# Attention: normalisation on GpSimd, the transposed tile in two halves, and the transposes one step later

## The chip, the core and the metric

One core of a Trainium2 chip runs the whole program in one launch. Its engines are TensorE (PE; its weight loads are PEld), VectorE (DVE), ScalarE (ACT), GpSimd (POOL) and SyncE (SP, which issues the weight loads from memory). Each has its own queue and works through it in order; between engines there are only semaphores. The metric is the device time of one execution in microseconds (us), median of several runs.

## The reference

Two layers of a transformer backbone over 512 latent tokens and 256 context tokens, width 1024. The change lies in the attention of each layer: 8 query heads of 64 share 2 key and value heads.

```python
def one_block(qi):
    s = jnp.einsum('bqhgd,bshd->bhgqs', qi, k).astype(jnp.float32)
    p = jax.nn.softmax(s, axis=-1).astype(v.dtype)
    return jnp.einsum('bhgqs,bshd->bqhgd', p, v)
```

In layer 0 the latent queries see all 768 keys and the context queries the 256 keys of the context. Layer 1, the last, needs only the latent queries. Around attention stand a pooling mixer, a convolution of 31 taps, gates, an output projection and a SwiGLU network.

## The kernel before

Every weight tile is split into a high and a low part of fp32r, and so is each activation, so that a product is three matmuls (high by high, high by low, low by high). SyncE loads weight slabs, ScalarE rounds them (`w_h`), GpSimd subtracts to get `w_l` (`split_run`), TensorE multiplies. A ring of four slabs is filled ahead of attention and not touched in it.

Attention is a loop over *tiles* (`units`): one head and 128 queries by 768 keys (large), or in layer 0 for the context 256 queries by 256 keys (small, 512 columns in all). Layer 0 has 40 tiles, every fifth of them small; layer 1 has 32 large ones. A tile goes through these stages:

- TensorE `scores` (L726) into one of two score regions of PSUM (A[0], A[1], two banks each);
- VectorE: row maximum (L1585, to `unit_stats`), negated and scaled (L1589);
- ScalarE: exponential with the row sum beside it (L1075), into one of two rows of `probs`;
- VectorE: reciprocal of the sum (L1596), normalisation of the row (L1599);
- TensorE `transposes` (L736, against the identity in `const`): 128x128 each, six or four a tile, into the one transposed region B, which is two banks of PSUM;
- ScalarE: copy of B as the high part, `pt0h` or `pt1h` (L1086);
- VectorE: B minus that copy as the low part, `pt0l` or `pt1l` (L1605), which also frees B;
- TensorE `values` (L757), nine matmuls a step, out to `o_raw` by ScalarE (L1063).

Each of the engines has its own Python loop over a step number u, and its queue is what that loop writes down. Before the change these loops do in step u: TensorE scores u+1, transposes u-1, values of tile u-2 or before; ScalarE exponential u, copy u-1; VectorE maximum u, negation u, reciprocal and normalisation u-1, subtraction u-2. `seen(...)` in a wait names the instruction that must have ended; `up(...)` gives an instruction its name. `t1`, `t2`, `t3` are scratch rows of 800 columns; `t2` is not used in attention before the change. The loops are written by hand; nothing reorders them.

Of the kernel before, what the change touches and what calls it, by code (L numbers as in the profile page):

```python
# [120 lines left out]
def build(nc, io, known):  # L121
# [33 lines left out]
    with ctx:  # L155
# [107 lines left out]
        def lo_of(ly):  # L263

            return 0 if ly == 0 else CTX
# [56 lines left out]
        def by_key_tile(ap, unit):  # L322
# [3 lines left out]
            return ap.rearrange("p (r k q) -> p k r q", k=CTX // P, q=P)  # L326

        def key_rows(ap, unit):
# [90 lines left out]
        def _(pool):  # L419
# [52 lines left out]


            split_run(0, 2)
            for k in range(1, KT, 2):
# [4 lines left out]
            for ly in range(LAYERS):  # L480
                lo = lo_of(ly)
                for j in range(KT):
# [26 lines left out]
        def _(pe):  # L509
# [146 lines left out]
            for ly in range(LAYERS):  # L656
# [74 lines left out]
                def transposes(u):  # L731
                    h, q0, nk, q, nq, b = us[u]
                    take("B", "pt", ly, u)
                    pe.wait_ge(*seen("normed", ly, u))
                    for k in range(nk * q_tiles(us[u]) // P):
                        ins = nc.tensor.transpose(at(B, k * P, (k + 1) * P), pr[:, u % 2, k * P:(k + 1) * P], ident)  # L736
                    ins.then_inc(*pe_done.up("pt", ly, u))

                def values(u, part, parts):
# [6 lines left out]
                    if part == 0:  # L746
# [3 lines left out]

                        pe.wait_ge(*seen("free", "pt", ly, u))
                    ph, pl = pt(b)
# [128 lines left out]
        def _(act):  # L881
# [113 lines left out]
            for ly in range(LAYERS):  # L995
# [70 lines left out]
                plan = value_steps(us)  # L1066
                for u in range(len(us) + 3):
                    if u < len(us):
                        h, q0, nk, q, nq, b = us[u]
                        act.wait_ge(*seen("negmax", ly, u))  # L1070
                        if u >= 2:
                            act.wait_ge(*seen("pt", ly, u - 2))
                        n, c = q_tiles(us[u]), 2 * (u % 8)
                        for r in range(n):
                            nc.scalar.activation(pr[:, u % 2, r * nk:(r + 1) * nk],  # L1075
                                                 at(A[u % 2], r * nk, (r + 1) * nk), ACT.Exp,
                                                 bias=ust[:, 1, c + r:c + r + 1], scale=q_scale(us[u])[:, r:r + 1],
                                                 accum_out=ust[:, 2, c + r:c + r + 1]).then_inc(
                                *(act_out.up("free", "scores", ly, u) if r == n - 1 else act_out.up()))
                    if 1 <= u <= len(us):  # L1080
                        h, q0, nk, q, nq, b = us[u - 1]
                        act.wait_ge(*seen("pt", ly, u - 1))
                        if q == 0 and b >= 4:
                            act.wait_ge(*seen("pv", ly, b - 4))
                        ph = pt(b)[0]
                        nc.scalar.activation(key_rows(ph, us[u - 1]),  # L1086
                                             by_key_tile(at(B, 0, nk * q_tiles(us[u - 1])), us[u - 1]),
                                             ACT.Copy).then_inc(*act_hi.up("pth", ly, u - 1))
                    for v, part, parts in plan.get(u - 1, ()):
                        if part == parts - 1:  # L1090
# [195 lines left out]
        def _(dve):  # L1286
# [235 lines left out]
            for ly in range(LAYERS):  # L1522
# [57 lines left out]
                for u in range(len(us) + 2):  # L1580
# [11 lines left out]
                    if 1 <= u <= len(us):  # L1592
                        h, q0, nk, q, nq, b = us[u - 1]
                        n, c = q_tiles(us[u - 1]), 2 * ((u - 1) % 8)
                        dve.wait_ge(*seen("free", "scores", ly, u - 1))
                        link(v.reciprocal(ust[:, 3, c:c + n], ust[:, 2, c:c + n]), dve_tmp)  # L1596
                        for r in range(n):
                            p_r = pr[:, (u - 1) % 2, r * nk:(r + 1) * nk]
                            v.tensor_scalar(p_r, p_r, ust[:, 3, c + r:c + r + 1], None, ALU.mult).then_inc(  # L1599
                                *(dve_tmp.up("normed", ly, u - 1) if r == n - 1 else dve_tmp.up()))  # L1600
                    if u >= 2:
                        h, q0, nk, q, nq, b = us[u - 2]
                        dve.wait_ge(*seen("pth", ly, u - 2))
                        ph, pl = pt(b)
                        v.tensor_tensor(key_rows(pl, us[u - 2]),  # L1605
                                        by_key_tile(at(B, 0, nk * q_tiles(us[u - 2])), us[u - 2]),
                                        key_rows(ph, us[u - 2]), ALU.subtract).then_inc(
                            *dve_lo.up("free", "pt", ly, u - 2))
                for j in range(BR):
# [369 lines left out]
```

## Time and profile before

| | |
|---|---|
| median of 3 runs | 2245.8 us (2245.16 to 2245.82) |
| profiled execution | 2242.06 us, its span 2240.3 us |
| busy in the span: PE, PEld, DVE, ACT, POOL | 2134.7, 1807.4, 1337.7, 794.9, 783.3 us |
| mean granted TensorE clock | 0.982 of 2.4 GHz |

The profile is of one execution. A row of the timeline gives start, duration, engine, line, operation, output<-input with shapes, the number of instructions merged, and in brackets the idle time before it and who ended it. A row of windows gives the stretch, its length, the busy time and count of PE, PEld, DVE, ACT and POOL, then the granted clock as a share of full speed, the share of DMA and GB/s. A row of waits gives the total time waited, how many times, and the longest. Ends of matmuls are modelled, so of TensorE start times are the safer reading.

### The profile page before, as it was taken

To read this page: it belongs to the slowest core of one execution; us is meant where nothing else is said; L and a number is where in the kernel's file an instruction comes from. 1 tells how busy PE (TensorE), PEld (TensorE's weight loads), DVE (VectorE), ACT (ScalarE), POOL (GpSimd) and SP (SyncE) were. 2 spreads that over 40 slices of the span, in tenths; PEclk is the share of its full clock that TensorE was granted. 3 is DMA by queue.
4 is the path that set the end of the run, shared out by engine and by line. 5 is a ranking of instruction groups with operands and counts; after the bars stand their busy time and mean duration, and the time that the engine had idled before them with its cause. 6 is when DMAs were issued, how large, how long until landed. Compare 5 with 4: busy or idle time off the path is not lost.

```text
span 2240.3 us, 27947 instructions
## 1 busy us (share of the span) xinstructions
PE 2134.7 (95%) x11302; PEld 1807.4 (81%) x11302; DVE 1337.7 (60%) x1812; ACT 794.9 (35%) x1154; POOL 783.3 (35%) x359
## 2 busy tenths in 40 slices
PE   6889899999999999999999987899999999999997
PEld 6777788888888888888888876677867877888885
DVE  6459899856774587847616674798954353101113
ACT  2446711142324522223212344572234344222223
POOL 3220023232334433423323345103444555444442
PEclk9999999999999999999999989999999999999998
DMA  7110012123344134534323221102222332323321
GB/s 295 38 47 1 1 52 70 43 88 112 105 159 151 58 119 134 187 101 135 105 85 111 94 95 66 48 1 66 88 78 90 108 123 82 97 94 95 94 85 66
DMA packets 63200, 205.24 MB, mean 92 GB/s; under 512 B 7136, under 2 KB 8288, under 8 KB 62816
## 3 DMA queue, kind: packets, MB, share of 16 engines
q1 hardware_dynamic: 57744, 190.87, 26.2%
q10 hardware_dynamic: 5328, 12.59, 1.5%
q8 instruction: 90, 1.47, 0.3%
q14 instruction: 38, 0.31, 0.0%
HBM read 197.79 MB, written 5.64 MB: 91 GB/s over the span
## 4 chain that ended last, share of the span: by engine, by line
PE 78%; DVE 17%; ACT 2%; issue 1%; DMA 1%; POOL 1%; ACTq 0%; DVEq 0%
PE ps L529 70%; DVE conv_acc L1624 3%; DVE ps L1624 2%; DVE unit_stats L1585 2%; PE ps L555 2%; DVE pt1l L1605 1%; DVE probs L1599 1%; DVE pt0l L1605 1%; PE ps L736 1%; PE ps L592 1%; PE ps L573 1%; PE ps L613 1%; PE ps L583 1%; PE ps L757 1%; PE ps L600 1%
## 5 line engine op out<-in xcount | busy, mean ns | idle before, releaser
L425 POOL TENSOR_TENSOR w_l<-w_raw,w_h 128x1024 fp32r<-128x1024 f32 (+3 forms) x296 | 683.7, 2314 | 1305.7 <-ACT w_h L893 1305.4
L529 PE MATMUL ps<-h_h,w_h 128*128 128x512 f32 (+1 forms) x1296 | 430.4, 372 | 5.9 <-ACT t L1145 4.2
L529 PE MATMUL ps<-h_l,w_h 128*128 128x512 f32 (+1 forms) x1296 | 426.1, 369 | 0.0
L529 PE MATMUL ps<-h_h,w_l 128*128 128x512 f32 (+1 forms) x1296 | 425.3, 368 | 0.0
L893 ACT ACTIVATE w_h<-w_raw 128x1024 fp32r<-128x1024 f32 (+3 forms) x296 | 280.5, 950 | 212.2 <-PE ps L529 148.6
L529 PEld LDWEIGHTS ps<-h_h,w_h 128*128 128x128 f32 x1296 | 244.8, 190 | 55.8 <-ACT t L1145 6.6
L529 PEld LDWEIGHTS ps<-h_h,w_l 128*128 128x128 f32 x1296 | 245.7, 190 | 43.6
L529 PEld LDWEIGHTS ps<-h_l,w_h 128*128 128x128 f32 x1296 | 245.4, 189 | 42.9 <-issue 1.2
L1485 DVE CUSTOM_DVE_ANT_0 ps<-ada_raw,c_row 128x1024 f32<-128x1024 f32 x160 | 268.4, 1677 | 9.1 <-DMA ada_raw<-in_ada 4.1
L529 PE MATMUL ps<-f_h,w_h 128*128 128x258 f32 (+1 forms) x672 | 173.1, 339 | 0.9 <-DVE t L1810 0.9
L529 PE MATMUL ps<-f_h,w_l 128*128 128x258 f32 (+1 forms) x672 | 173.5, 340 | 0.0
L529 PE MATMUL ps<-f_l,w_h 128*128 128x258 f32 (+1 forms) x672 | 172.4, 338 | 0.0
L529 PE MATMUL ps<-mid_h,w_l 128*128 128x512 f32 (+1 forms) x528 | 160.7, 359 | 0.0
L529 PE MATMUL ps<-mid_h,w_h 128*128 128x512 f32 (+1 forms) x528 | 160.0, 357 | 0.1
L529 PE MATMUL ps<-mid_l,w_h 128*128 128x512 f32 (+1 forms) x528 | 159.1, 355 | 0.0
L1624 DVE SCALAR_TENSOR_TENSOR ps<-conv_in,vec,ps 128x512 f32<-128x512 f32 (+1 forms) x180 | 143.8, 845 | 2.1
L529 PEld LDWEIGHTS ps<-f_h,w_h 128*128 128x128 f32 x672 | 127.5, 190 | 16.1 <-DVE t L1810 1.2
L529 PEld LDWEIGHTS ps<-f_l,w_h 128*128 128x128 f32 x672 | 127.1, 189 | 14.6
L529 PEld LDWEIGHTS ps<-f_h,w_l 128*128 128x128 f32 x672 | 127.0, 189 | 14.6
L529 PEld LDWEIGHTS ps<-mid_h,w_h 128*128 128x128 f32 x528 | 99.4, 188 | 16.2 <-DVE acc L1835 0.4
L529 PEld LDWEIGHTS ps<-mid_l,w_h 128*128 128x128 f32 x528 | 99.2, 188 | 15.5
L529 PEld LDWEIGHTS ps<-mid_h,w_l 128*128 128x128 f32 x528 | 99.2, 188 | 14.7
(236 smaller groups left out, 3222.6 us busy)
## 6 DMA issues: line engine op xcount, KB each, us to landing
w_raw<-in_w SPq DMA_DIRECT2D x222, 512.0 KB, 3.6
ada_raw<-in_ada SPq DMA_DIRECT2D x80, 512.0 KB, 3.6
w_raw<-in_w SPq DMA_DIRECT2D x50, 256.0 KB, 3.2
ada_first<-in_ada SPq DMA_DIRECT2D x16, 512.0 KB, 6.7
w_raw<-in_w SPq DMA_DIRECT2D x16, 384.0 KB, 3.1
x<-in_x ACTq DMA_DIRECT2D x8, 384.0 KB, 17.6
x_again<-in_x ACTq DMA_DIRECT2D x8, 384.0 KB, 7.7
x_between<-x SPq DMA_DIRECT2D x8, 384.0 KB, 2.3
```

Source lines behind the costliest of these rows:

```text
L425: nc.gpsimd.tensor_tensor(wl[:, s % RING, 0:n], raw[:, s % RAW, 0:n], wh[:, s % RING, 0:n], ALU.subtract).then_inc(split, 1)
L529: ins = nc.tensor.matmul(at(out, c0, c1), w[:, s % RING, b * P:(b + 1) * P], m[:, kt, first + c0:first + c1], start=(kt == 0 and n == 0), ...
L555: ins = nc.tensor.matmul(at(out, c0, c1), w[:, s % RING, b * P:(b + 1) * P], m[:, k, first + c0:first + c1], start=(i == 0 and n == 0), st ...
L573: ins = nc.tensor.matmul(DD[:, 2 * k:2 * k + 2], ada_first[:, n % ADA_SLOTS, b * P:(b + 1) * P], silu_c[:, b, :], start=(b == 0), stop=(b ...
L583: ins = nc.tensor.matmul(at(B if w == "B" else OD, c0, c1), mat, src(c0, c1), start=True, stop=True)
L592: ins = nc.tensor.matmul(token_sum(kind, TOK[kind] + t, 1), src[:, t * P:(t + 1) * P], ones[:, 0:1], start=start and first, stop=stop and ...
L600: ins = nc.tensor.matmul(token_sum("q", c, 2), src[:, t * P:(t + 1) * P], blk[:, 0:P:HD], start=True, stop=True)
L893: nc.scalar.activation(wh[:, n % RING, 0:nb * P], raw[:, n % RAW, 0:nb * P], ACT.Copy).then_inc(*rounded.up())
L1485: link(v.tensor_tensor_reduce(out=scratch, in0=tile, in1=c_row[:, s, :], scale=1.0, scalar=0.0, op0=ALU.mult, op1=ALU.add, accum_out=mod[: ...
L1585: link(v.reduce_max(ust[:, 0, c:c + n], at(A[u % 2], 0, n * nk).rearrange("p (r k) -> p r k", k=nk), AX.X), dve_tmp)
L1605: v.tensor_tensor(key_rows(pl, us[u - 2]), by_key_tile(at(B, 0, nk * q_tiles(us[u - 2])), us[u - 2]), key_rows(ph, us[u - 2]), ALU.subtrac ...
L1624: return v.scalar_tensor_tensor(out=taps_of(ly, j), in0=src, scalar=w, in1=taps_of(ly, j), op0=ALU.mult, op1=ALU.add)
```

## The change

GpSimd does the normalisation in a loop of its own (`probabilities`), behind the weight slabs that it splits before attention; VectorE keeps the reciprocal. Region B is treated as two halves, one bank each: six transposes become twice three (four twice two), with a semaphore after each half, and ScalarE's copy and VectorE's subtraction are two instructions each. TensorE transposes tile u-2 in step u in place of u-1, ScalarE copies u-2 in place of u-1, the values follow one step later; VectorE's subtraction stays at tile u-2. Three rows of probabilities go round (the two of `probs`, and `t2`).

```diff
+        def unit_probs(u):
+            return (pr[:, 0], pr[:, 1], t2)[u % 3]
+        def half_tiles(unit, part):
+            if q_tiles(unit) == 1:
+                return [3 * part + k for k in range(3)]
+            return [2 * part + k for k in range(2)]
+        def half_from(unit, part):
+            c = 2048 + 512 * part
+            return psf[:, c:c + P * len(half_tiles(unit, part))].rearrange("p (k q) -> p k q", q=P)
...
+            def probabilities(ly):
+                for u, (h, q0, nk, q, nq, b) in enumerate(units(ly)):
+                    n, c = q_tiles((h, q0, nk, q, nq, b)), 2 * (u % 8)
+                    pool.wait_ge(*seen("recip", ly, u))
+                    for r in range(n):
+                        p_r = unit_probs(u)[:, r * nk:(r + 1) * nk]
+                        nc.gpsimd.tensor_scalar(p_r, p_r, ust[:, 3, c + r:c + r + 1], None, ALU.mult).then_inc(
+                            *(pool_norm.up("normed", ly, u) if r == n - 1 else pool_norm.up()))
...
                 def transposes(u):
                     h, q0, nk, q, nq, b = us[u]
-                    take("B", "pt", ly, u)
                     pe.wait_ge(*seen("normed", ly, u))
-                    for k in range(nk * q_tiles(us[u]) // P):
-                        ins = nc.tensor.transpose(at(B, k * P, (k + 1) * P), pr[:, u % 2, k * P:(k + 1) * P], ident)
-                    ins.then_inc(*pe_done.up("pt", ly, u))
+                    if u == 0:
+                        take("B", "pt", ly, len(us) - 1, 1)
+                    for part in range(2):
+                        if u:
+                            pe.wait_ge(*seen("free", "pt", ly, u - 1, part))
...
+                        ins.then_inc(*pe_done.up("pt", ly, u, part))
...
-                for u in range(len(us) + 2):
+                for u in range(len(us) + 3):
                     if u + 1 < len(us):
                         scores(u + 1)
-                    if 1 <= u <= len(us):
-                        transposes(u - 1)
-                    for step in plan.get(u, ()):
+                    if 2 <= u <= len(us) + 1:
+                        transposes(u - 2)
+                    for step in plan.get(u - 1, ()):
                         values(*step)
...
-                        if u >= 2:
-                            act.wait_ge(*seen("pt", ly, u - 2))
+                        if u >= 3:
+                            act.wait_ge(*seen("pt", ly, u - 3, 1))
...
-                    if 1 <= u <= len(us):
-                        h, q0, nk, q, nq, b = us[u - 1]
-                        act.wait_ge(*seen("pt", ly, u - 1))
+                    if 2 <= u <= len(us) + 1:
+                        h, q0, nk, q, nq, b = us[u - 2]
...
+                        for part in range(2):
+                            act.wait_ge(*seen("pt", ly, u - 2, part))
+                            nc.scalar.activation(half_to(pt(b)[0], us[u - 2], part), half_from(us[u - 2], part),
+                                                 ACT.Copy).then_inc(*act_hi.up("pth", ly, u - 2, part))
...
-                        link(v.reciprocal(ust[:, 3, c:c + n], ust[:, 2, c:c + n]), dve_tmp)
-                        for r in range(n):
-                            p_r = pr[:, (u - 1) % 2, r * nk:(r + 1) * nk]
-                            v.tensor_scalar(p_r, p_r, ust[:, 3, c + r:c + r + 1], None, ALU.mult).then_inc(
-                                *(dve_tmp.up("normed", ly, u - 1) if r == n - 1 else dve_tmp.up()))
+                        v.reciprocal(ust[:, 3, c:c + n], ust[:, 2, c:c + n]).then_inc(*dve_tmp.up("recip", ly, u - 1))
...
                     if u >= 2:
                         h, q0, nk, q, nq, b = us[u - 2]
-                        dve.wait_ge(*seen("pth", ly, u - 2))
                         ph, pl = pt(b)
...
+                        for part in range(2):
+                            dve.wait_ge(*seen("pth", ly, u - 2, part))
+                            v.tensor_tensor(half_to(pl, us[u - 2], part), half_from(us[u - 2], part),
+                                            half_to(ph, us[u - 2], part), ALU.subtract).then_inc(
+                                *dve_lo.up("free", "pt", ly, u - 2, part))
```

ScalarE's queue at the end of attention in layer 1, before. L1075 is an exponential, L1086 the copy of a transposed tile, L1063 the way out of a result; the last exponential is that of tile 31.

```order
L1075 ACTIVATE probs,unit_stats<-ps,unit_stats,token_rs 128x768 [waits pe_done,dve_tmp]
L1086 ACTIVATE pt1h<-ps 128x6x128 [waits pe_done]
L1075 ACTIVATE probs,unit_stats<-ps,unit_stats,token_rs 128x768 [waits pe_done,dve_tmp]
L1086 ACTIVATE pt1h<-ps 128x6x128 [waits pe_done]
L1063 ACTIVATE o_raw<-ps 64x256 [waits pe_done]
L1086 ACTIVATE pt1h<-ps 128x6x128 [waits pe_done]
```

The same place after, with L1115, L1126 and L1103 for the three; `t` is the third row of probabilities.

```order
L1115 ACTIVATE probs,unit_stats<-ps,unit_stats,token_rs 128x768 [waits pe_done,dve_tmp]
L1126 ACTIVATE pt1h<-ps 128x3x128 [waits pe_done] x2
L1103 ACTIVATE o_raw<-ps 64x256 [waits pe_done]
L1115 ACTIVATE probs,unit_stats<-ps,unit_stats,token_rs 128x768 [waits pe_done,dve_tmp]
L1126 ACTIVATE pt1h<-ps 128x3x128 [waits pe_done] x4
L1103 ACTIVATE o_raw<-ps 64x256 [waits pe_done]
L1126 ACTIVATE pt1h<-ps 128x3x128 [waits pe_done] x2
L1103 ACTIVATE o_raw<-ps 64x256 [waits pe_done] x2
```

Before, one copy stands behind each exponential and is that of the tile before it. After, the two half copies behind each exponential belong to the tile two before it, so that behind the last exponential there are four of them ahead of one `o_raw` (tiles 29 and 30), and then two more (tile 31).

VectorE's queue at the last two maxima of layer 1, before: L1585 maximum, L1589 negation, L1596 reciprocal, L1599 normalisation, L1605 subtraction.

```order
L1585 TENSOR_REDUCE unit_stats<-ps 128x1 [waits pe_done]
L1589 SCALAR_TENSOR_TENSOR unit_stats<-unit_stats,token_rs 128x1 [waits dve_tmp]
L1596 RECIPROCAL unit_stats<-unit_stats 128x1 [waits act_out]
L1599 TENSOR_SCALAR probs<-probs,unit_stats 128x768 [waits dve_tmp]
L1605 TENSOR_TENSOR pt1l<-ps,pt1h 128x6x128 [waits act_hi]
L1585 TENSOR_REDUCE unit_stats<-ps 128x1 [waits pe_done]
L1589 SCALAR_TENSOR_TENSOR unit_stats<-unit_stats,token_rs 128x1 [waits dve_tmp]
L1596 RECIPROCAL unit_stats<-unit_stats 128x1 [waits act_out]
L1599 TENSOR_SCALAR probs<-probs,unit_stats 128x768 [waits dve_tmp]
L1605 TENSOR_TENSOR pt1l<-ps,pt1h 128x6x128 [waits act_hi]
```

And after (L1624, L1628, L1635, L1641).

```order
L1624 TENSOR_REDUCE unit_stats<-ps 128x1 [waits pe_done]
L1628 SCALAR_TENSOR_TENSOR unit_stats<-unit_stats,token_rs 128x1 [waits dve_tmp]
L1635 RECIPROCAL unit_stats<-unit_stats 128x1 [waits act_out]
L1641 TENSOR_TENSOR pt1l<-ps,pt1h 128x3x128 [waits act_hi] x2
L1624 TENSOR_REDUCE unit_stats<-ps 128x1 [waits pe_done]
L1628 SCALAR_TENSOR_TENSOR unit_stats<-unit_stats,token_rs 128x1 [waits dve_tmp]
L1635 RECIPROCAL unit_stats<-unit_stats 128x1 [waits act_out]
L1641 TENSOR_TENSOR pt1l<-ps,pt1h 128x3x128 [waits act_hi] x2
```

The normalisation is gone from the queue, and the subtraction, still that of tile u-2 in step u, is two instructions of three 128-column blocks, each with its own wait for ScalarE.

## Rows read from the trace of the kernel before

**Rows 1.** Stage windows: attention of each layer, then a steady stretch of layer 1.
```profile
156.70:274.50 117.80, 102.96 (x724) 86.94 (x725) 105.07 (x209) 80.17 (x161) 2.58 (x2) 0.96 0.03 10
1424.50:1521.60 97.10, 86.58 (x611) 71.89 (x612) 87.81 (x161) 63.86 (x114) 2.85 (x2) 0.98 0.04 12
1440.00:1500.00 60.00, 57.01 (x412) 47.49 (x411) 58.52 (x108) 42.60 (x77) 0.00 (x0) 1.00 0.00 1
```

**Rows 2.** Chain of waits, layer 1: start us, us, engine and tile.
```profile
1441.18 0.93 DVE unit_stats L1585
...
1442.14 0.16 DVE unit_stats L1589
1442.30 0.08 DVE unit_stats L1596
...
1442.41 0.62 DVE probs L1599
1443.03 0.93 DVE pt1l L1605
```

**Rows 3.** Timeline, VectorE, two row maxima three steps apart.
```profile
1441.15 0.96 DVE L1585 TENSOR_REDUCE unit_stats<-ps 128x1 f32<-128x768 f32 x1
...
1449.46 0.96 DVE L1585 TENSOR_REDUCE unit_stats<-ps 128x1 f32<-128x768 f32 x1
```

**Rows 4.** Who waited for whom, layer 1, 1440 to 1500 us.
```profile
ACT pt1h L1086 <- PE ps L736: 10.3, 12, 1.0
```

**Rows 5.** Timeline, start of attention in layer 1, VectorE and ScalarE.
```profile
1427.99 0.99 ACT L1075 ACTIVATE probs<-ps,unit_stats,token_rs 128x768 f32<-128x768 f32 x1 [2.57 <-DVE unit_stats L1589]
...
1428.78 0.16 DVE L1589 SCALAR_TENSOR_TENSOR unit_stats<-unit_stats,token_rs 128x1 f32<-128x1 f32 x1
...
1428.97 0.99 ACT L1075 ACTIVATE probs<-ps,unit_stats,token_rs 128x768 f32<-128x768 f32 x1
```

**Rows 6.** Timeline, end of layer 1: a copy and the subtraction behind it.
```profile
1514.20 0.81 ACT L1086 ACTIVATE pt1h<-ps 128x768 fp32r<-128x768 f32 x1 [0.99 <-PE ps L736]
...
1515.04 0.96 DVE L1605 TENSOR_TENSOR pt1l<-ps,pt1h 128x768 fp32r<-128x768 f32 x1 [0.98 <-ACT pt1h L1086]
```

**Rows 7.** Groups by shape in layer 0's attention: busy us, mean ns, idle before.
```profile
L1075 ACT ACTIVATE probs<-ps,unit_stats,token_rs 128x256 f32<-128x256 f32 x16 | 8.8, 557 | 0.1
...
L1086 ACT ACTIVATE pt0h<-ps 128x512 fp32r<-128x512 f32 x4 | 2.4, 598 | 3.1 <-PE ps L736 3.1
...
L1585 DVE TENSOR_REDUCE unit_stats<-ps 128x2 f32<-128x512 f32 x8 | 5.4, 680 | 0.0
...
L1605 DVE TENSOR_TENSOR pt0l<-ps,pt0h 128x512 fp32r<-128x512 f32 x4 | 2.7, 684 | 0.0
```

**Rows 8.** Timeline, VectorE, layer 0: from step 2 to step 39.
```profile
162.96 0.96 DVE L1585 TENSOR_REDUCE unit_stats<-ps 128x1 f32<-128x768 f32 x1 [0.89 <-PE ps L726]
...
266.91 0.96 DVE L1605 TENSOR_TENSOR pt1l<-ps,pt1h 128x768 fp32r<-128x768 f32 x1 [0.29 <-ACT pt1h L1086]
```

**Rows 9.** GpSimd by shape, whole kernel, operations over 128x768.
```profile
L425 POOL TENSOR_TENSOR w_l<-w_raw,w_h 128x768 fp32r<-128x768 f32 x16 | 30.5, 1907 | 50.5 <-ACT w_h L893 50.5
...
L431 POOL TENSOR_TENSOR norm_tmp<-norm_tmp 128x768 f32<-128x768 f32 x4 | 10.1, 2541 | 8.9 <-ACT norm_tmp L908 8.9
```

**Rows 10.** Timeline, TensorE, one step of layer 1.
```profile
1441.24 0.88 PE L736 MATMUL ps<-const,probs 128*128 128x128 f32 x6
...
1441.87 0.36 PE L757 MATMUL ps<-pt0h,v_h 128*64 128x256 f32 x1
...
1443.03 0.87 PE L726 MATMUL ps<-k_split,q_split 128*128 128x256 f32 x4
```

**Rows 11.** TensorE, 1.7 us windows, layer 0: length, busy (count), granted clock, DMA.
```profile
165.50:167.20 1.70, 1.10 (x10) 1.00 0.00 0
167.20:168.90 1.70, 0.28 (x4) 0.88 0.00 0
168.90:170.60 1.70, 1.70 (x8) 0.50 0.03 10
```

More of the change, by code:

```diff
@@ L326, in by_key_tile, with half_to @@
             return ap.rearrange("p (r k q) -> p k r q", k=CTX // P, q=P)
+        def unit_probs(u):
[7 more added lines that the diff above has]
+            return psf[:, c:c + P * len(half_tiles(unit, part))].rearrange("p (k q) -> p k q", q=P)
+        def half_to(ap, unit, part):
+            if q_tiles(unit) == 1:
+                return key_rows(ap, unit)[:, 3 * part:3 * part + 3, :]
+            return ap[:, 0:CTX // P, part * P:(part + 1) * P]
         def key_rows(ap, unit):
@@ L481, in _ @@
                 lo = lo_of(ly)
+                split_run(at_s, ly * SLABS + S_CONV + 1 + RING)
+                at_s = ly * SLABS + S_CONV + 1 + RING
+                probabilities(ly)
                 for j in range(KT):
@@ L732, in transposes @@
                     h, q0, nk, q, nq, b = us[u]
-                    take("B", "pt", ly, u)
                     pe.wait_ge(*seen("normed", ly, u))
-                    for k in range(nk * q_tiles(us[u]) // P):
-                        ins = nc.tensor.transpose(at(B, k * P, (k + 1) * P), pr[:, u % 2, k * P:(k + 1) * P], ident)
-                    ins.then_inc(*pe_done.up("pt", ly, u))
+                    if u == 0:
[3 more added lines that the diff above has]
+                            pe.wait_ge(*seen("free", "pt", ly, u - 1, part))
+                        for i, k in enumerate(half_tiles(us[u], part)):
+                            ins = nc.tensor.transpose(half_from(us[u], part)[:, i, :], unit_probs(u)[:, k * P:(k + 1) * P],
+                                                      ident)
+                        ins.then_inc(*pe_done.up("pt", ly, u, part))
                 def values(u, part, parts):
@@ L749, in values @@
                             pe.wait_ge(*seen("tile", ly, "v"))
-                        pe.wait_ge(*seen("free", "pt", ly, u))
+                        pe.wait_ge(*seen("free", "pt", ly, u, 1))
                     ph, pl = pt(b)
@@ L1066, in _ @@
                 plan = value_steps(us)
-                for u in range(len(us) + 3):
+                for u in range(len(us) + 4):
                     if u < len(us):
@@ L1079, in _ @@
                                 *(act_out.up("free", "scores", ly, u) if r == n - 1 else act_out.up()))
-                    if 1 <= u <= len(us):
-                        h, q0, nk, q, nq, b = us[u - 1]
-                        act.wait_ge(*seen("pt", ly, u - 1))
+                    if 2 <= u <= len(us) + 1:
+                        h, q0, nk, q, nq, b = us[u - 2]
                         if q == 0 and b >= 4:
                             act.wait_ge(*seen("pv", ly, b - 4))
[L1085 to L1089, printed above, removed]
+                        for part in range(2):
+                            act.wait_ge(*seen("pt", ly, u - 2, part))
+                            nc.scalar.activation(half_to(pt(b)[0], us[u - 2], part), half_from(us[u - 2], part),
+                                                 ACT.Copy).then_inc(*act_hi.up("pth", ly, u - 2, part))
+                    for v, part, parts in plan.get(u - 2, ()):
                         if part == parts - 1:
```

6 lines of the change are left out of this document (1 added, 5 removed).

## The prediction

> **What bounds the kernel now.** I first read the stage windows [rows 1]. TensorE carries most of the kernel, but in the two attention stages (117.8 and 97.1 us) another engine is the full one: in the steady 60 us of layer 1 VectorE is busy 58.52 us, ScalarE 42.60, GpSimd nothing. The chain of waits over that stretch [rows 2] names VectorE alone, in five pieces per step: row maximum 0.93 us, negated maximum 0.16, reciprocal 0.08, normalisation 0.62, subtraction for the low part 0.93. Two row maxima three steps apart start at 1441.15 and 1449.46 [rows 3], so a step takes 8.31 / 3 = 2.77 us. The waits [rows 4] show ScalarE with slack: its copies of the transposed tile waited 10.3 us in 12 steps for the transposes, which themselves waited for VectorE's subtraction to free the only transposed tile. Before the change, then, each step is one lap of VectorE's queue, and everything that it needs from ScalarE was finished a step earlier.
>
> **What the change removes.** The normalisation leaves VectorE: 0.62 us of the 2.77 [rows 2]. It runs on GpSimd, which is idle there [rows 1].
>
> **What the halves add.** The subtraction of a 128x768 tile takes 0.96 us [rows 6], of 128x512 0.684 [rows 7], so 0.27 per 256 columns; from the 0.93 that it holds the queue [rows 2] a half of 384 columns holds it 0.93 - 0.41 = 0.52 to 0.53 us. Two halves are 1.06, which is 0.13 more than before. ScalarE's copy: 0.81 [rows 6] against 0.598 [rows 7], so 0.49 for 384 columns and 0.38 for 256. VectorE's own work per step falls to 0.93 + 0.16 + 0.08 + 2 x 0.53 and some 0.04 of gaps = 2.27 us. By that count alone each step would gain 0.50 us. The Trainium skill ("Perfetto Trace Analysis", section Optimizing Scalar/DVE Operations) says that grouping work into larger operations helps a saturated engine, and that breaking it up helps one that is not saturated but makes others wait. The 0.13 above is what the first half of that rule costs here; by the second half the split would pay nothing as long as VectorE stays full. The sum below needs neither.
>
> **What the moved copy does.** Here the order of the queues decides. Before, ScalarE in step u does the exponential of tile u and then the copy of tile u-1; VectorE subtracts tile u-1 only in step u+1. After, ScalarE in step u does exponential u and then the copy of tile u-2, while VectorE subtracts tile u-2 in that same step u. The transposes moved back one step, and the copy with them, but the subtraction did not. The exponential stands ahead of the copy in ScalarE's queue and waits for VectorE's negated maximum of this very step. So the two engines now hand one chain to and fro, and none of it overlaps the next step, because the next row maximum stands behind the second subtraction in VectorE's queue. The lap for a 768-column tile:
> maximum to start of negated maximum, 1442.14 - 1441.15 = 0.99 [rows 2, 3];
> start of negated maximum to start of exponential, 1428.97 - 1428.78 = 0.19, taken as 0.20 [rows 5];
> exponential to the next operation on ScalarE, 1428.97 - 1427.99 = 0.98 [rows 5];
> copy of the first half 0.49 (above);
> copy's end to subtraction's start, 1515.04 - (1514.20 + 0.81) = 0.03 [rows 6];
> two halves of the subtraction, 0.53 each, back to back, since the second copy is ready 0.4 us after the first and the first subtraction holds VectorE for 0.53.
> Sum: 0.99 + 0.20 + 0.98 + 0.49 + 0.03 + 1.06 = 3.75 us, against 2.77: **0.98 us more per step**, although VectorE has 0.50 less to do. It will stand idle about 1.5 us per step, waiting for the copy.
>
> **Covers that I cost at nothing.** GpSimd: no row shows a multiplication by a per-partition scalar there. Below, VectorE's 0.62 [rows 2]; above, a 128x768 operation with two inputs, 1.91 us on average and 2.54 in the slowest group [rows 9]. I take 1.9, the plainer of the nearest rows, and keep 0.6 to 2.6. It starts some 1.2 us into step u+1, and its tile is copied only in step u+2, 2.2 us in; less the two transposes, over 3 us remain, and the lap of 3.75 leaves GpSimd room for one such operation. The Trainium skill ("GPSIMD Engine Reference", section Engine selection) has one-input work on GpSimd at roughly line rate, an estimate of under 1 us. It is hidden by either figure, so the step stays at 3.75. TensorE: transposes 0.63, values 1.16, scores at most 0.87 [rows 10], 2.66 us per lap of 3.75; the transposes of tile u-2 can run as soon as the halves of tile u-3 are subtracted, about two us ahead of the copy. The third row of probabilities lets an exponential wait for transposes three steps back instead of two; nothing waited there, so it is worth nothing.
>
> **The sum.** Layer 1: 32 tiles, of which steps 2 to 31 hold both a maximum and a subtraction: 30 x 0.98 = +29.4 us. Layer 0, steps 2 to 39: before, 162.96 to 266.91 + 0.96, 104.9 us [rows 8]. After, a large maximum and exponential 0.99 + 0.20 + 0.98 = 2.17, thirty times; a small one (context, 512 columns) 0.71 + 0.20 + two exponentials of 0.55 [rows 7] = 2.01, eight times; a large copy and subtraction 1.58, 31 times; a small one 0.38 + 0.03 + 2 x 0.40 = 1.21, seven times: 65.1 + 16.1 + 49.0 + 8.5 = 138.7. That is +33.8. The end of each layer, two tiles of transposes 0.88, copy 0.81 and subtraction 0.96 in a row [rows 6, 10], goes in halves that overlap, about 1.1 us less for each tile, and the slower normalisation shows there once: -2 per layer, -4. Sum 29.4 + 33.8 - 4 = +59 us. What follows attention starts later by that much and is otherwise the same: its first weight slabs lie ready before attention either way. The profiled execution took 2242.06 us (span 2240.3 and 1.8 around it), so 2301; the median of the three timed runs is 3.7 above it, 2245.8, so **about 2305 us**, 2.6% slower.
>
> **Rivals.**
> Faster: VectorE's lap alone decides and each step takes 2.27. Large steps 64 x 0.50 = 32 us and nearly nothing on the small ones, some 2213 us. For it speaks the whole chain of waits [rows 2], which is VectorE from end to end. It needs the copy of tile u-2 to be done when the negated maximum of step u is, 1.15 us into the step; that is so only if the copy does not stand behind exponential u, and the queue has it behind. The point of decision is the order of two instructions on ScalarE. 8%.
> No change: gain and loss cancel, the copy coming 1 us earlier than I have it, 2246 us. No row supports such a figure. 3%.
> TensorE's clock: it had 57.01 busy of 60 us [rows 1], and gets gaps. In layer 0 the granted clock stood at 1.00 (2.4 GHz) in 165.50 to 167.20, and after a window with 0.28 us busy of 1.7 it was at 0.50 (1.2 GHz) [rows 11]. At half the clock its 2.66 per step become up to 5.3, less what of it is drain, say 4.9, and it would be the bound. In all 68 steps that is 1.15 x 68 = +78, 2383 us; in a third of them +26, 2331. Against it: that fall came behind a stretch in which it hardly ran, and in the new lap its longest gap, between the values and the next scores, is about 1 us. 14%, at 2331.
> GpSimd: its multiplication takes longer than the lap of 3.75. The row with 2.54 us [rows 9] shows that such an operation can be stretched by 0.6 over its usual 1.9. If it stood still for all of a maximum and two halves, 0.93 + 1.06, it would take 3.9, and 0.15 x 68 = +10, 2315; at 4.5 us +51, 2356. In the Trainium skill ("Perfetto Trace Analysis", Optimizing Scalar/DVE Operations) GpSimd and VectorE share a read port of SBUF, so moving work between the two may not help; that is this rival, and no run here shows it yet. 5%.
> My forecast, the lap of 3.75: 70%. Its own range comes from the lap, 3.60 to 3.90, hence 2295 to 2315.
>
> **How the numbers follow.** A measurement of this kernel tells about 0.2%, 4.5 us, from no change. Slower by more: 70 + 14 + 5 = 89%; within: 3%; faster: 8%. The range reaches from a lap of 3.55 (2291) to the clock lost in a third to a half of the steps, **2290 to 2335**.
>
> **What would show it.** Row maxima of layer 1 start 3.75 us apart; in the waits VectorE's subtraction waits for ScalarE's copy, 1.5 us a step; ScalarE's copy no longer waits for the transposes; the chain alternates between VectorE and ScalarE; GpSimd's operations end long before their transposes. Wrong if VectorE is busy nine tenths of the stage (the copy was early), if the granted clock shows 0.5 in the steady part, or if the transposes wait for GpSimd.

## The result, and the profile after

| | before | after |
|---|---|---|
| median (range), 4 runs each | 2245.81 us (2245.16 to 2246.70) | 2295.60 us (2293.89 to 2298.93) |
| profiled execution, its span | 2242.06, 2240.3 us | 2293.89, 2292.1 us |
| attention, layer 0: first scores to first matmul behind | 156.67 to 273.94: 117.27 us | 155.86 to 300.99: 145.13 us |
| attention, layer 1 | 1424.53 to 1520.99: 96.46 us | 1451.19 to 1572.01: 120.82 us |

The changed kernel is slower: after over before is 1.0223, with a 95% interval of 1.0206 to 1.0241, which is +50 us on the medians. The two attention stages hold all of it: +27.86 and +24.36 are 52.2 us, and the spans of the two profiled executions differ by 51.8.

The stage windows of the changed kernel answer to [rows 1]; the third is again a steady 60 us of layer 1. The columns are length, then busy time and count of TensorE, its weight loads, VectorE, ScalarE and GpSimd, then granted clock, DMA share, GB/s.

```profile
155.90:307.20 151.30, 118.26 (x756) 90.84 (x757) 87.62 (x209) 85.55 (x206) 89.34 (x51) 0.98 0.03 8
1451.20:1574.00 122.80, 96.65 (x617) 74.75 (x618) 70.00 (x163) 66.47 (x148) 73.42 (x34) 0.97 0.03 10
1480.00:1540.00 60.00, 47.86 (x313) 36.12 (x312) 34.98 (x83) 33.78 (x77) 37.31 (x17) 1.00 0.00 1
```

In the third window no engine is full any more. VectorE had 58.52 of 60 us [rows 1] and has 34.98, ScalarE 33.78, GpSimd 37.31, TensorE 47.86. The stage got longer while every engine got idle time: that fits a chain that goes through several queues, and not a loaded engine. The chain of waits in that layer shows it, and answers to [rows 2] (start, length, engine and tile):

```profile
1464.11 0.88 DVE unit_stats L1624
...
1465.01 0.17 DVE unit_stats L1628
...
1465.23 0.86 issue
1466.10 0.19 ACT probs L1115
1466.29 0.39 ACT pt0h L1126
...
1466.70 1.02 DVE pt0l L1641 x2
1467.72 0.88 DVE unit_stats L1624
```

Before, five pieces of VectorE followed each other. Now VectorE (maximum, negation) hands to ScalarE (exponential, then the copy of an older tile that stands behind it), and ScalarE hands back (the subtraction of that tile), and only then comes the next maximum. The 0.86 called issue lies within the exponential, which runs from 1465.21 for 0.99. The VectorE timeline of the same step, which answers to [rows 3], has in brackets what an operation waited for:

```profile
1463.09 1.02 DVE L1641 TENSOR_TENSOR pt0l<-ps,pt0h 128x384 fp32r<-128x384 f32 x2 [1.46 <-ACT pt0h L1126]
1464.03 0.95 DVE L1624 TENSOR_REDUCE unit_stats<-ps 128x1 f32<-128x768 f32 x1
...
1466.70 1.02 DVE L1641 TENSOR_TENSOR pt0l<-ps,pt0h 128x384 fp32r<-128x384 f32 x2 [1.46 <-ACT pt0h L1126]
1467.64 0.95 DVE L1624 TENSOR_REDUCE unit_stats<-ps 128x1 f32<-128x768 f32 x1
```

Two maxima are 1467.64 - 1464.03 = 3.61 us apart, against 2.77 before, and VectorE stands still for 1.46 of it, each time for ScalarE's copy. Over 1440 to 1530 the waits say the same (us in total, times, longest); the copies' wait for the transposes of [rows 4] is gone from them:

```profile
DVE pt0l L1641 <- ACT pt0h L1126: 17.5, 12, 1.5
...
PEld ps L775 <- POOL probs L503: 9.8, 13, 1.0
```

The last row is one that the prediction had put among the signs of an error: the transposes do wait for GpSimd. The groups by shape in layer 0 show why (busy us, mean ns, idle before):

```profile
L503 POOL TENSOR_SCALAR probs<-probs,unit_stats 128x768 f32<-128x768 f32 x21 | 46.4, 2207 | 27.1 <-DVE unit_stats L1635 27.1
...
L1641 DVE TENSOR_TENSOR pt0l<-ps,pt0h 128x384 fp32r<-128x384 f32 x32 | 16.3, 552 | 23.8 <-ACT pt0h L1126 23.8
...
L1126 ACT ACTIVATE pt0h<-ps 128x384 fp32r<-128x384 f32 x32 | 13.8, 486 | 0.0
...
L503 POOL TENSOR_SCALAR probs<-probs,unit_stats 128x256 f32<-128x256 f32 x12 | 11.0, 928 | 8.1 <-DVE unit_stats L1635 8.1
```

The multiplication takes 2.207 us for 768 columns. That it costs nothing in the lap is read from one step of layer 0 (timeline, all engines):

```profile
163.46 2.21 POOL L503 TENSOR_SCALAR probs<-probs,unit_stats 128x768 f32<-128x768 f32 x1 [0.56 <-DVE unit_stats L1635]
...
165.72 0.87 PE L775 MATMUL ps<-const,probs 128*128 128x128 f32 x6 [0.52 <-POOL probs L503]
...
167.92 0.86 ACT L1126 ACTIVATE pt0h<-ps 128x384 fp32r<-128x384 f32 x2
```

GpSimd ends at 165.67, the transposes run from 165.72 to 166.59, and the copy of their tile starts at 167.92: 1.33 us of slack are left.

### The profile page after: what moved, and what is told of

It reads as the page before. It is cut to its first block, busy times and chain, and to the rows that moved or that the text cites. A ratio compares the mean times of both kernels' runs of the same rounds, so it can differ in the third digit from the quotient of the medians.

```text
span 2292.1 us, 28089 instructions
## 1 busy us (share of the span) xinstructions
PE 2153.9 (94%) x11302; PEld 1808.6 (79%) x11302; DVE 1300.9 (57%) x1804; ACT 797.5 (35%) x1226; POOL 941.3 (41%) x439
## 4 chain that ended last, share of the span: by engine, by line
PE 75%; DVE 16%; ACT 4%; issue 4%; DMA 1%; POOL 1%; ACTq 0%; DVEq 0%
PE ps L564 68%; DVE conv_acc L1659 3%; DVE unit_stats L1624 3%; DVE ps L1659 2%; PE ps L590 2%; DVE pt0l L1641 2%; DVE pt1l L1641 1%; PE ps L648 1%; PE ps L608 1%; PE ps L627 1%; ACT probs L1115 1%; PE ps L618 1%; DVE unit_stats L1628 1%; ACT pt0h L1126 1%; ACT pt1h L1126 1%
## 5 line engine op out<-in xcount | busy, mean ns | idle before, releaser
L503 POOL TENSOR_SCALAR probs<-probs,unit_stats 128x768 f32<-128x768 f32 (+1 forms) x55 | 105.9, 1928 | 63.7 <-DVE unit_stats L1635 63.7
```

The lines of the kernel that those rows point to most:

```text
L503: nc.gpsimd.tensor_scalar(p_r, p_r, ust[:, 3, c + r:c + r + 1], None, ALU.mult).then_inc(*(pool_norm.up("normed", ly, u) if r == n - 1 els ...
```

## The experiments

The theory is that of the prediction, called the chain theory in what follows: exponential u, copy u-2 and subtraction u-2 stand in one step, and hand one chain over and back. One rival says that GpSimd's multiplication causes the loss (the GpSimd theory), another that the halves do (the halves theory). Every kernel was timed beside the kernel before on the same chip; where two experiments are compared, their ratios to it are. The lap is the median distance of two row maxima of 768 columns in layer 1. No kernel leaves anything out of the computation; the two named "extra" add a multiplication whose result is not used.

Seven of the twelve times lie outside the range that I had given for them, by 0.3 to 7.8 us: e_sub_later, e_dve_norm, e_pool_only, e_copy_first, e_later_whole, e_halves_only and e_later_dve_norm. None of the twelve lies where a rival theory had it.

| | what differs | median (range), us | ratio to before [95%] | lap, us |
|---|---|---|---|---|
| e_sub_later | after, subtraction one step later | 2210.71 (2208.35 to 2212.77) | 0.9860 [0.9835, 0.9886] | 2.41 |
| e_shift_only | before, shift and third row alone | 2314.77 (2311.96 to 2319.39) | 1.0327 [1.0299, 1.0355] | 3.87 |
| e_dve_norm | after, normalisation on VectorE | 2298.94 (2297.72 to 2302.01) | 1.0256 [1.0230, 1.0282] | 3.61 |
| e_whole_tile | after, without the halves | 2320.05 (2313.64 to 2321.42) | 1.0339 [1.0306, 1.0372] | 3.87 |
| e_pool_only | before, normalisation on GpSimd alone | 2272.27 (2270.65 to 2276.85) | 1.0129 [1.0109, 1.0149] | 2.9 and 3.4 in turns |
| e_copy_first | after, copy ahead of exponential | 2276.30 (2274.60 to 2276.91) | 1.0142 [1.0126, 1.0159] | 3.24 |
| e_gp_extra | after, 0.93 us more on GpSimd per tile | 2301.88 (2297.95 to 2305.42) | 1.0257 [1.0236, 1.0278] | 3.61 |
| e_later_whole | e_sub_later without the halves | 2249.84 (2245.63 to 2252.52) | 1.0028 [1.0015, 1.0041] | 2.86 |
| e_halves_only | before, halves alone | 2233.69 (2231.71 to 2239.37) | 0.9969 [0.9953, 0.9984] | 2.72 |
| e_later_dve_norm | e_sub_later, normalisation on VectorE | 2235.11 (2234.24 to 2236.84) | 0.9967 [0.9954, 0.9980] | 2.72 |
| e_all_later_only | before, everything behind the normalisation one step later | 2253.58 (2248.60 to 2259.47) | 1.0046 [1.0031, 1.0061] | 2.86 |
| e_later_gp_extra | e_sub_later, 0.93 us more on GpSimd per tile | 2266.85 (2264.73 to 2270.06) | 1.0109 [1.0093, 1.0124] | 3.08 |

### The subtraction one step later

```
-                for u in range(len(us) + 2):
+                for u in range(len(us) + 3):
...
-                    if u >= 2:
-                        h, q0, nk, q, nq, b = us[u - 2]
+                    if u >= 3:
+                        h, q0, nk, q, nq, b = us[u - 3]
```

> The changed kernel with one edit: VectorE subtracts tile u-3 in step u instead of tile u-2, so its copy was made a step earlier. Chain theory (the lap is ScalarE's exponential, then its copy, then VectorE's subtraction of one and the same step): the lap falls from 3.61 us to that of the busiest engine, 2.4 to 2.5, and the time lands below the kernel before, 2212 to 2228 us, with no wait of VectorE for the copy. GpSimd theory (its 2.21 us multiplication and what waits for it make the lap): hardly any gain, 2280 to 2300. Halves theory (twice the instructions and semaphores): no gain, about 2296.

A few lines of the changed kernel, and 2210.71 us come out instead of 2295.60: the ratios differ by 0.0363, which is 82 us, and the lap falls from 3.61 to 2.41, 68 x 1.20 = 82 us. GpSimd's multiplication and the halves are untouched, so neither of them by itself is what costs the 50 us. VectorE no longer waits for the copy, but for the scores:

```profile
1459.30 0.96 DVE L1624 TENSOR_REDUCE unit_stats<-ps 128x1 f32<-128x768 f32 x1 [0.26 <-PE ps L761]
```

Its chain of waits in layer 1 is TensorE alone:

```profile
1458.57 0.69 PE ps L761 x4
1459.26 0.66 PE ps L775 x6
1459.91 1.06 PE ps L797 x9
```

Scores 0.69, transposes 0.66, values 1.06: 2.41 us. This kernel is faster than both, than the kernel before by 1.4%. GpSimd is nearly full in it, with about 0.2 us idle between two operations (timeline):

```profile
1463.04 2.21 POOL L503 TENSOR_SCALAR probs<-probs,unit_stats 128x768 f32<-128x768 f32 x1 [0.21 <-DVE unit_stats L1635]
```

### The shift alone, put into the kernel before

```
+        def unit_probs(u):
+            return (pr[:, 0], pr[:, 1], t2)[u % 3]
...
-                    if 1 <= u <= len(us):
-                        transposes(u - 1)
+                    if 2 <= u <= len(us) + 1:
+                        transposes(u - 2)
...
-                    if 1 <= u <= len(us):
-                        h, q0, nk, q, nq, b = us[u - 1]
+                    if 2 <= u <= len(us) + 1:
+                        h, q0, nk, q, nq, b = us[u - 2]
```

> The kernel before with only the shift: transposes and ScalarE's copy of tile u-2 in step u and a third row of probabilities; VectorE normalises, whole tile. Chain theory: lap 0.99 + 0.20 + 0.98 + 0.84 + 0.90 = 3.9 us, the normalisation hidden in VectorE's wait, hence +1.13 x 68 = +75, 2310 to 2325 us. GpSimd theory and halves theory: as before, 2240 to 2250.

The shift by itself costs more than the whole change: 0.0327 of the time, 73 us, with a lap of 3.87. The chain has the same hand-over with whole operations in it:

```profile
1489.79 0.88 DVE unit_stats L1605
...
1490.69 0.17 DVE unit_stats L1609
...
1491.97 0.71 ACT pt1h L1107
...
1492.71 0.96 DVE pt1l L1626
1493.66 0.87 DVE unit_stats L1605
```

VectorE still does the normalisation here, in 0.62 us, and the row is absent from the chain: it fits into the time in which VectorE waits for the copy. The chain theory stands; both rivals would need GpSimd or the halves for the loss, and neither is in this kernel.

### Normalisation back on VectorE; the tile whole again

```
-                        v.reciprocal(ust[:, 3, c:c + n], ust[:, 2, c:c + n]).then_inc(*dve_tmp.up("recip", ly, u - 1))
+                        link(v.reciprocal(ust[:, 3, c:c + n], ust[:, 2, c:c + n]), dve_tmp)
+                        for r in range(n):
+                            p_r = unit_probs(u - 1)[:, r * nk:(r + 1) * nk]
+                            v.tensor_scalar(p_r, p_r, ust[:, 3, c + r:c + r + 1], None, ALU.mult).then_inc(
```

> The changed kernel with the normalisation back on VectorE. Chain theory: VectorE waits 1.46 us a step for the copy, so its 0.62 fits in, lap 3.61 as with GpSimd; the end of each layer a little shorter: 2290 to 2297 us. GpSimd theory: the loss goes away, 2235 to 2255.

The lap is 3.61 with GpSimd and 3.61 without it; the ratios, 1.0223 and 1.0256, have intervals that overlap. In the changed kernel the move of 0.62 us per step off VectorE is worth nothing that can be told. The time came out 2 us over my range, far from the 2235 to 2255 us of the GpSimd theory. The second kernel undoes the halves:

```
-                    for part in range(2):
+                    for part in range(1):
...
-                            ins = nc.tensor.transpose(half_from(us[u], part)[:, i, :], unit_probs(u)[:, k * P:(k + 1) * P],
+                            ins = nc.tensor.transpose(at(B, k * P, (k + 1) * P), unit_probs(u)[:, k * P:(k + 1) * P],
```

> The changed kernel without the halves: GpSimd normalises, shift kept, one transposed tile, one copy, one subtraction. Chain theory: the copy grows from 0.51 to 0.84 before the subtraction can start, the subtraction holds 0.90 instead of 0.94, so the lap is 3.9, +0.3 x 68 = +20: 2312 to 2322 us. Halves theory: faster than the changed kernel, 2250 to 2275. GpSimd theory: the same as the changed kernel, 2290 to 2300.

It is slower than the changed kernel, by 0.0116 or 26 us, at 3.87 a lap. So the halves are a gain of 0.26 us per step inside this chain: the subtraction starts behind half a copy, 0.39 instead of 0.71 in the chain, and only 0.06 come back in the length of the subtraction, 1.02 instead of 0.96. The halves theory falls.

### GpSimd alone, in the kernel before

```
-                            v.tensor_scalar(p_r, p_r, ust[:, 3, c + r:c + r + 1], None, ALU.mult).then_inc(
...
+                        nc.gpsimd.tensor_scalar(p_r, p_r, ust[:, 3, c + r:c + r + 1], None, ALU.mult).then_inc(
```

> The kernel before with only the normalisation moved to GpSimd (no shift, no halves). GpSimd takes 2.21 us where VectorE took 0.62, and the transposes of the same step wait for it, then the copy and the subtraction one step on. Chain theory: this loop becomes the lap, about 3.05 us, +20 us: 2258 to 2272. Theory that VectorE's 0.62 is a gain wherever it goes: 2205 to 2215.

Without the shift the 2.21 us lie on the path: +29 us. The chain goes round once in two tiles:

```profile
1454.89 2.21 POOL probs L497
...
1457.15 0.89 PE ps L769 x6
...
1458.06 0.82 ACT pt0h L1120
...
1458.91 0.96 DVE pt0l L1635
1459.87 0.93 DVE unit_stats L1618
...
1461.15 2.21 POOL probs L497
```

From one multiplication to the next on that chain, 1461.15 - 1454.89 = 6.26 us for two tiles, 3.1 each instead of 2.77. So the shift is what makes room for the slow multiplication, and costs more than it saves as long as the subtraction does not move with it.

### The copy ahead of the exponential

```
                 for u in range(len(us) + 4):
+                    if 2 <= u <= len(us) + 1:
+                        h, q0, nk, q, nq, b = us[u - 2]
...
+                            nc.scalar.activation(half_to(pt(b)[0], us[u - 2], part), half_from(us[u - 2], part),
...
                     if u < len(us):
...
-                    if 2 <= u <= len(us) + 1:
-                        h, q0, nk, q, nq, b = us[u - 2]
...
-                            nc.scalar.activation(half_to(pt(b)[0], us[u - 2], part), half_from(us[u - 2], part),
```

> The changed kernel with ScalarE's copy of tile u-2 ahead of exponential u in each step. Chain theory: the exponential no longer lies between VectorE's negation and its subtraction; but the copy then waits for GpSimd and the transposes, and the exponential behind it: lap 3.0 to 3.15, 2256 to 2272 us. If the place of the exponential did not matter: 2296.

The swap brings back some 0.37 us per step and 0.8% of the time, less than I had expected (a lap of 3.0 to 3.15, 2256 to 2272 us); it came to 3.24 and 2276.30. The point of decision of my first rival is thus real, but it does not lead to 2213. The chain shows what takes over:

```profile
1461.80 0.98 ACT t L1123 x2
...
1462.82 0.96 PE ps L761 x4
1463.79 0.34 PE ps L775 x3
...
1464.15 0.35 ACT pt1h L1114
...
1464.54 0.48 ACT pt1h L1114
1465.03 0.98 ACT probs L1123 x2
```

From exponential to exponential by way of the scores, half of the transposes and two copies, 1465.03 - 1461.80 = 3.23 us. The scores wait for the exponential to free their banks, the transposes stand behind the scores in TensorE's queue, and the copies now stand ahead of the exponential. I had put GpSimd into this chain; it isn't in it, and the scores are. One chain is opened and another closes.

### More work on GpSimd, in the changed kernel and in the better one

```
                    pool.wait_ge(*seen("recip", ly, u))
+                    pool.wait_ge(*pool_norm.ago(1))
+                    nc.gpsimd.tensor_scalar(t1[:, 0:256], const[:, 0:256], ust[:, 3, c:c + 1], None, ALU.mult).then_inc(
+                        *pool_norm.up())
```

The new wait asks for the last but one of GpSimd's own multiplications.

> The changed kernel with one more multiplication of 128x256 on GpSimd per tile, ahead of each normalisation, of no use (0.93 us each). Chain theory: GpSimd's 3.14 us still fit in the lap of 3.61 and the transposes still end before the copy; only each layer's start and end grow: 2296 to 2304 us. GpSimd theory: + 72 x 0.93 = +67, 2355 to 2365.

> e_sub_later with the useless multiplication of e_gp_extra (0.93 us of GpSimd per tile). There GpSimd is nearly full (2.21 of 2.40 us), so it becomes the lap: 2.21 + 0.93 + 0.19 = 3.3 us, +0.9 x 68 = +62 over e_sub_later, 2266 to 2285 us, where the same edit cost the changed kernel 6 us. If GpSimd were off the path here too: 2211 to 2218.

In the changed kernel 0.93 us more per tile leave the lap at 3.61, and the median goes from 1.0223 to 1.0257 of before. That is 8 us, and the intervals touch. In the traces the attention of layer 0 is 2.2 us longer than in the changed kernel and that of layer 1 2.8 us (147.28 and 123.61 against 145.13 and 120.82). In layer 1 1.35 of it lie between the third maximum and the fourth (4.97 instead of 3.62) and 1.44 between the last maximum and the first matmul behind attention (11.91 instead of 10.47): the extra operation counts at the start and the end of a layer, not in its laps. The rest lies outside attention, where the two kernels are the same. In e_sub_later the same edit costs 0.67 us per lap and 0.0249 of the time, 56 us; 68 x 0.67 = 46 of them are in the laps, and 8 more between the last maximum and the end of attention of the two layers. GpSimd's timeline there has no idle time:

```profile
1458.05 0.93 POOL L502 TENSOR_SCALAR t<-const,unit_stats 128x256 f32<-128x256 f32 x1
1458.95 2.21 POOL L506 TENSOR_SCALAR probs<-probs,unit_stats 128x768 f32<-128x768 f32 x1
1461.13 0.93 POOL L502 TENSOR_SCALAR t<-const,unit_stats 128x256 f32<-128x256 f32 x1
```

The lap is GpSimd's, 3.08. I had expected 3.3, with the 0.19 us of waiting kept; it is gone, and the time lies at the lower edge of my range. It follows that the cover I relied on exists only because the changed kernel's lap is so long; once that is mended, GpSimd is the next limit, 0.2 us behind TensorE.

### What the parts are worth once the subtraction has moved

e_later_whole is e_sub_later with the loop over one part instead of two, as in e_whole_tile; e_later_dve_norm is e_sub_later with the VectorE lines of e_dve_norm.

> As e_sub_later (subtraction of tile u-3 in step u, GpSimd normalises) but with the tile whole. Chain theory: transposes 0.88, copy 0.82, subtraction 0.97 and then again the transposes into the only transposed tile: a loop of 2.7 us, so about 30 us slower than e_sub_later: 2232 to 2242. If the halves bring nothing: 2211.

> As e_sub_later (subtraction of tile u-3 in step u, halves) but with the normalisation back on VectorE. Nothing waits across the step, and VectorE is full again: 0.93 + 0.16 + 0.08 + 0.62 + 0.94 and gaps, lap 2.75 to 2.8: 2238 to 2250 us, some 32 us slower than e_sub_later. If GpSimd brought nothing there: 2211.

Both come out well above 2210.71, by 0.017 and 0.011 of the time: with the subtraction in its place, both the halves and the move to GpSimd pay. I missed e_later_whole, whose 2249.84 lies over the range I had given. Its chain is one tile's path through the only transposed tile:

```profile
1469.92 0.82 ACT pt1h L1120
...
1470.76 0.97 DVE pt1l L1635
1471.73 0.14 issue
1471.87 0.86 PE ps L769 x6
```

Copy, subtraction, transposes, copy: 2.83 us. I had left out the 0.14 us between the subtraction's end and the first transpose; the same 0.14 stands in it at every step, and again ahead of the values at the end of the changed kernel. In the kernel before, the transposes follow the subtraction that releases them after 0.04 us:

```profile
1513.24 0.04 issue
1513.29 0.89 PE ps L736 x6
```

There `transposes` waits for the subtraction first and for the normalisation second; in this kernel it is the other way round. Whether that order makes the 0.10 us, some 7 us in 68 steps, is not tested. In e_later_dve_norm the chain is VectorE's again, 2.72 us: five pieces as in [rows 2], with a subtraction in halves.

### Halves alone, and everything later alone

The first puts the loop over two parts, with a bank each, into the kernel before (here one of its lines; the third row of probabilities stays out, `unit_probs` gives the two rows of `probs` in turn):

```
-                        ins = nc.tensor.transpose(at(B, k * P, (k + 1) * P), pr[:, u % 2, k * P:(k + 1) * P], ident)
+                            ins = nc.tensor.transpose(half_from(us[u], part)[:, i, :], unit_probs(u)[:, k * P:(k + 1) * P],
```

The second is e_shift_only with the edit of e_sub_later.

> The kernel before with only the halves (two banks, two copies, two subtractions; VectorE normalises, no shift). VectorE's queue stays the lap: its subtractions hold it 0.94 us in place of 0.93, so the lap stays at 2.77 to 2.79 and only the end of each layer is shorter: 2238 to 2247 us, no change to be told. Theory that halves cost: 2250 or more.

> The kernel before with transposes, copy, subtraction and values all one step later and the third row of probabilities; VectorE normalises, whole tile. The order of before is restored between the engines, so no loss of the kind of e_shift_only: lap 2.8 to 2.87 (VectorE's queue, or the loop over the one transposed tile as in e_later_whole), 2244 to 2256 us. If the loss of e_shift_only came from the shift itself: 2315.

The halves alone are a small gain, 0.3%, where I had expected none. The chain of e_halves_only shows from which row:

```profile
1463.77 0.88 DVE unit_stats L1611
...
1465.56 0.93 DVE pt1l L1632 x2
```

The two halves hold the queue for 0.93 us, exactly what the whole subtraction held, and the maximum behind them holds it for 0.88 instead of 0.93 [rows 2]. Counted from start to start, the 0.05 us lie ahead of the subtraction: the first half starts 0.54 us behind the normalisation (1462.22 to 1462.76), the whole one 0.59 (1442.41 to 1443.00). Why is not shown. The lap is 2.72, and 68 x 0.05 = 3.4 us of the 7 are that. The other half lies at the ends of the layers, where the halves overlap: from the last maximum to the first matmul behind attention it is 7.45 us instead of 8.92 in layer 0, and 8.75 instead of 10.57 in layer 1. e_all_later_only is no gain, but slower by 0.5% (1.0046): it meets the same 2.86 as e_later_whole. Moving the steps apart alone leaves the loop through the transposed tile, which the halves open.

## Why the prediction came out as it did

**The mechanism.** The direction and its cause were forecast, and are shown. The lap alternates between VectorE and ScalarE, VectorE waits 1.46 us a step for the copy (1.5 forecast), and the undoing of that one order takes all of the loss back and more. The time, 2295.60 us, lies in the range, 9 us below the forecast of 2305. Two terms of the sum were mis-sized, in opposite directions, and one of the signs of an error did appear.

**The lap, term by term.** Forecast 0.99, 0.20, 0.98, 0.52 and 1.06, in all 3.75. In the changed kernel's layer 0 the starts are 162.14 maximum, 163.13 negation, 163.33 exponential, 164.31 copy, 164.82 subtraction, 165.76 next maximum: 0.99, 0.20, 0.98, 0.51 and 0.94, in all 3.62. The first four hold to 0.01. One of them is in part luck: the 0.19 from negation to exponential was read from an exponential that also stood right behind another one (1427.99 + 0.98 = 1428.97, [rows 5]), so that row could not show which of the two it had waited for. **The mis-sized term is that of the two halves of the subtraction**: 1.06 us, measured 0.94. I took from 768 and 512 columns a slope and so a fixed part, and charged the fixed part twice. A half does last 552 ns, but the second starts before the first is over. The pair holds the queue for 0.94 us from its start to the next maximum. A whole subtraction held it for 0.93 in the laps of the kernel before and for 0.87 in those of e_shift_only (1488.84 to 1489.71); so the cut costs 0.01 to 0.07 us, and not 0.13. Why the whole one takes two values is not shown.

The Trainium skill ("Perfetto Trace Analysis", section Optimizing Scalar/DVE Operations) says that each instruction has an overhead that keeps the engine busy, and that the recorded latency contains about twice that, since its closing half overlaps with the next instruction. On the overlap the trace agrees: 2 x 0.552 = 1.10 us of durations, and 0.94 us of queue.

**The stages.** For the steps that hold both a maximum and a subtraction the forecast was +33.8 us in layer 0 and +29.4 in layer 1. From the maximum of step 2 to the end of the last such subtraction the traces have 133.55 us against 104.91, which is +28.6, and 108.43 against 83.10, +25.3. That is 9.3 us less than forecast, 0.14 in each of the 68 steps.

**The ends** make up for 2 us of that. They were put at -2 us per layer. The prediction's own parts don't give this: two tiles at -1.1, and the slower normalisation once, 1.9 - 0.62 = +1.3, are -0.9. From the last of those subtractions to the first matmul behind attention it is 5.30 us against 6.07 in layer 0 and 6.78 against 7.76 in layer 1, so -0.8 and -1.0. Together: 59.2 - 9.3 + 2.2 = 52.1 us, and the two stages grew by 52.2; the medians differ by 50.

**GpSimd.** Taken as 1.9 us within 0.6 to 2.6, measured 2.21. The conclusion, that it is hidden, held, by 1.33 us of slack; but the transposes wait for it, and "end long before their transposes" was wrong. That was named as a sign that the forecast fails; it does not, since the copy of the tile comes later still. The room was there only ahead of the copy. In the Trainium skill ("GPSIMD Engine Reference", section Engine selection) one-input work runs at roughly line rate; an estimate from that was under 1 us. The measured 2.207 and 0.928 us for 768 and 256 columns disagree, 2.5 ns for each further column, and the measurement decides.

At the end of layer 1 the multiplication stands in the chain with 2.22 us, once per layer as forecast:

```profile
1565.40 2.22 POOL probs L503
...
1567.66 0.56 PE ps L775 x3
```

**The rivals.** The faster one fell as its own condition said, since the copy stands behind the exponential; the swap of the two showed that even then another chain decides. The GpSimd rival fell with e_dve_norm and e_gp_extra. Nor is there a sign that the two engines hold each other up: in e_sub_later, where VectorE is busy 43.83 of the 50 us from 1420 to 1470, the multiplication still takes 2.21 us and VectorE's maximum beside it 0.96, as in the kernel before. The clock did not decide: it stood at 1.00 in the steady window above. It was low at the start of each layer, as in the kernel before, and in layer 1 once more a few laps in (windows, columns as before):

```profile
1465.00:1468.00 3.00, 3.00 (x14) 2.77 (x13) 1.53 (x5) 1.84 (x4) 2.20 (x1) 0.51 0.00 0
```

At 0.51, so at the 1.2 GHz level, TensorE was busy without a gap, yet the maxima at 1464.03 and 1467.64 are 3.61 us apart, as elsewhere. So one lap at the low level was absorbed; what a clock that is low in every lap would cost, which I had put at a lap of 4.9, no run shows.

## What to carry to other kernels

With in-order queues, moving a producer one step later and not its consumer puts both into the same step; write down for each queue what stands ahead of the hand-over and count the chain, before counting busy time. Here the change cost 50 us with the subtraction left in its step, and gained 31 with the subtraction moved along, and what GpSimd and the halves were worth (nothing and 26 us, or 24 and 38 us) depended on that. An edit that seems free in one kernel is to be tried with the limit that hides it removed: 0.93 us on GpSimd cost 8 us in one place and 56 in the other.

## What the runs showed of the hardware

- GpSimd multiplies 128x768 by a scalar per partition in 2.21 us, VectorE in 0.62.
- A subtraction of 768 columns cut in two, back to back on VectorE, held its queue 0.93 to 0.94 us from its start to that of the next maximum, though each half is recorded with 0.552. The whole one held it 0.93 in the laps of the kernel before, and 0.87 to 0.88 in those of e_shift_only and e_whole_tile.
- Between the end of a VectorE subtraction and the TensorE work that it releases lay 0.14 us ahead of the values, and ahead of the transposes in e_later_whole and e_all_later_only; it was 0.04 ahead of the transposes in the kernel before. From TensorE to ScalarE, and between ScalarE and VectorE either way, it was 0.02.
